# Two edits in a hybrid transformer kernel on one core: another order in the drain of the scan, and a first norm that scales all tiles in place

### What is the reference?

```python
for layer in range(DEPTH):
    m = (silu(c) @ mod_w[layer] + mod_b[layer])
    sh_a, sc_a, ga, sh_f, sc_f, gf = split(m, 6)
    h = rms_norm(x, g[0]) * (1.0 + sc_a) + sh_a        # the first norm; the same for the context
    y = mixer(h, ...)                                  # layer 0: one wide projection first
    x = x + ga * rms_norm(y, g[1])
    f = rms_norm(x, g[2]) * (1.0 + sc_f) + sh_f
    x = x + gf * rms_norm(swiglu(f, w1, w3, w2), g[3])

# layer 1, behind the scan that gives y (head by head, 64 channels each):
yn = (y - mean) * rsqrt(var + GN_EPS) * ln_w + ln_b
out = ((yn + bonus) * g) @ w_o
```

### Which lines change?

In the first norm, DVE scales all eight tiles ahead of the modulation's columns, in place of Y instead of in the ring of two; ACT reads them there. The columns and then the low planes follow.

In the drain of the scan, four tiles move (`YS` and `FIN` to the extra region, `EB` and `GTS` to `hyc`), so that what the high planes of the output projection's weights overwrite is last used by `ys` of the last group. SP waits for this `ys` instead of `z`, loads all eight weight tiles of the output projection, and only then waits for `z` and loads X back. ACT writes seven of the eight high planes of Z in the last group's round behind `gt`, once PE has passed `n_1`; DVE makes the seven low planes behind the last step of the recurrence, ahead of `cen`. PE no longer waits for `z`: it goes by the planes and the weights, and waits behind the first pass for `gt` and `f1`, which free the banks of the next two weight tiles.

```diff
         def mixout_pe(pe):
             split_first_pe(pe, mixout, SPLITS["mixout"], SPLIT_MIXOUT)
+            pe.wait_ge(act_done, AC["gt", CT - 1])
+            pe.wait_ge(dve_done, DV["f1", CT - 1])
...
         def norm_scale_dve(v, q, src, n, residual=None, split=None, gains=0, between=None,
-                           each=None):
+                           each=None, early=None):
...
-            if between:
-                between()
             v.wait_ge(rstd_ready, q + 1)
...
             for t in range(CT):
-                if residual is None and t >= 2:
+                if residual is None and t >= 2 and not early:
                     v.wait_ge(normed, NORMED_BASE[q] + t - 1)
...
-                ins = nc.vector.tensor_tensor(flat(SCL[:, t % 2, 0:n]), flat(src(t)), rstd, ALU.mult)
+                dst = early(t) if early else SCL[:, t % 2, 0:n]
+                ins = nc.vector.tensor_tensor(flat(dst), flat(src(t)), rstd, ALU.mult)
                 ins.then_inc(scaled, 1)
-                if split and t:
+                if split and t and not early:
                     lower(t - 1)
...
+            if early:
+                between()
+                for t in range(CT - 1):
+                    lower(t)
             if split:
                 lower(CT - 1)
...
-                    last = nc.scalar.activation(dest(t, s0, s1), SCL[:, t % 2, s0:s1], ACT.Identity,
+                    raw = early(t) if early else SCL[:, t % 2, :]
+                    last = nc.scalar.activation(dest(t, s0, s1), raw[:, s0:s1], ACT.Identity,
...
-        KROOT, VROOT, KA1, W2S, A2S, BLK, YB, PROD, XB, LV, RSTEP, YS, FIN, EB, GTS, G2S, G2S2 = carve(
-            ARENA[5], [2 * NCH // 2, L // TC, CT, 128, 128, 512, 512, 512, 512, 4 * TC, 2 * L, L, L, L, L, 128, 128])
-        MK, RUN = carve(EXTRA, [4 * TC, T])
+        KROOT, VROOT, KA1, W2S, A2S, BLK, YB, PROD, XB, LV, RSTEP, G2S, G2S2 = carve(
+            ARENA[5], [2 * NCH // 2, L // TC, CT, 128, 128, 512, 512, 512, 512, 4 * TC, 2 * L, 128, 128])
+        MK, RUN, YS, FIN = carve(EXTRA, [4 * TC, T, L, L])
+        EB, GTS = carve(hyc, [L, L])
...
-            sp.wait_ge(dve_done, DV["z", CT - 1])
-            sp.dma_start(X[:, :, 0:L], x_keep).then_inc(x_back, 16)
+            sp.wait_ge(pe_done, PEM["ys", CT - 1])
...
                     AC.done(nc.scalar.activation(GTS, PS[:, front_bank("cg", i) + 1, 0:L], ACT.Copy), "gt", i)
+                if i == CT - 1:
+                    act.wait_ge(pe_done, PEM["n_1", i])
+                    for k in range(CT - 1):
+                        nc.scalar.activation(ZH[:, k, :], Z[:, k, :], ACT.Copy).then_inc(input_hi, 1)
...
                 if here(i):
                     steps(i, 10)
+                if i == CT - 1:
+                    for k in range(CT - 1):
+                        v.wait_ge(input_hi, SPLIT_MIXOUT + k + 1)
+                        nc.vector.tensor_tensor(ZL[:, k, :], Z[:, k, :], ZH[:, k, :].bitcast(F32), ALU.subtract)\
+                          .then_inc(input_split, 1)
...
             dense_load(sp, mixout)
+            sp.wait_ge(dve_done, DV["z", CT - 1])
+            sp.dma_start(X[:, :, 0:L], x_keep).then_inc(x_back, 16)
             dense_load(sp, gate1)
...
-            pe.wait_ge(dve_done, DV["z", CT - 1])
             mixout_pe(pe)
...
-            for k in range(CT):
-                act.wait_ge(dve_done, DV["z", CT - 1])
-                nc.scalar.activation(ZH[:, k, :], Z[:, k, :], ACT.Copy).then_inc(input_hi, 1)
+            act.wait_ge(dve_done, DV["z", CT - 1])
+            nc.scalar.activation(ZH[:, CT - 1, :], Z[:, CT - 1, :], ACT.Copy).then_inc(input_hi, 1)
```

More of the change, by code:

```diff
@@ L524, in norm_scale_dve, with norm_shift_act @@
                 each(CT - 1)
-        def norm_shift_act(act, q, n, l, k, dest, split=None):
+        def norm_shift_act(act, q, n, l, k, dest, split=None, early=None):
             def upper(t):
@@ L2956, in _ @@
             act.wait_ge(gains_ready, 1)
-            norm_shift_act(act, 0, T, 0, 0, lambda t, s0, s1: Y[:, t, s0:s1], SPLIT[0])
+            norm_shift_act(act, 0, T, 0, 0, lambda t, s0, s1: Y[:, t, s0:s1], SPLIT[0],
+                           early=lambda t: Y[:, t, :])
             inproj_act(act)
@@ L3016, in _ @@
             inputs_dve(v)
-            norm_scale_dve(v, 0, lambda t: X[:, t, :], T, split=SPLIT[0], between=lambda: mod_cols_dve(v, 0))
+            norm_scale_dve(v, 0, lambda t: X[:, t, :], T, split=SPLIT[0], between=lambda: mod_cols_dve(v, 0),
+                           early=lambda t: Y[:, t, :])
             for i in range(2):
@@ L3034, in _ @@
             scan_dve(v)
-            for k in range(CT):
-                v.wait_ge(input_hi, SPLIT_MIXOUT + k + 1)
-                nc.vector.tensor_tensor(ZL[:, k, :], Z[:, k, :], ZH[:, k, :].bitcast(F32), ALU.subtract)\
-                  .then_inc(input_split, 1)
+            v.wait_ge(input_hi, SPLIT_MIXOUT + CT)
+            nc.vector.tensor_tensor(ZL[:, CT - 1, :], Z[:, CT - 1, :], ZH[:, CT - 1, :].bitcast(F32), ALU.subtract)\
+              .then_inc(input_split, 1)
             v.wait_ge(x_back, 16)
```

### Where does the old version spend its time?

How to read it: one execution, slowest core, us unless ns; L and a number is a source line. 1 busy time by engine, 2 the same in 40 slices (tenths; PEclk the granted TensorE clock), 3 DMA queues, 4 the chain that set the end, 5 groups by cost and what they waited for, 6 DMA issues and landing times. The chain is left out here.

```text
span 2571.5 us, 50330 instructions
## 1 busy us (share of the span) xinstructions
PE 2311.7 (90%) x22240; PEld 1932.0 (75%) x22240; DVE 944.5 (37%) x1475; ACT 666.0 (26%) x1032; POOL 857.4 (33%) x699
## 2 busy tenths in 40 slices
PE   5899976998789999999939998999999867999997
PEld 3788854555489999999907987888888745888785
DVE  4110066792220000022378215677777523000123
ACT  4110065431230000112232133444444213111112
POOL 2133200100224344334205444333333223666562
PEclk8999988998889999999959999999999968999998
DMA  5655520001112212211202343222222121332221
GB/s 219 224 194 199 218 91 17 0 1 59 40 43 64 65 57 65 65 59 59 59 27 69 115 139 83 41 41 42 42 42 41 21 83 50 98 98 91 89 98 66
DMA packets 139266, 204.06 MB, mean 79 GB/s; under 512 B 87783, under 2 KB 97511, under 8 KB 131912
## 3 DMA queue, kind: packets, MB, share of 16 engines
q1 hardware_dynamic: 139080, 201.26, 24.7%
HBM read 183.93 MB, written 17.30 MB: 78 GB/s over the span
## 5 line engine op out<-in xcount | busy, mean ns | idle before, releaser
L258 POOL CAST TMP_r<-WR 128x1024 fp32r<-128x1024 f32 x120 | 126.9, 1058 | 749.9 <-DMA WR<-in_ffn_w_dram 438.0
L277 PE MATMUL PS<-H_r,TMP_r 128*128 128x384 f32 (+1 forms) x1088 | 331.4, 360 | 13.8 <-DVE Y_r L492 13.8
L277 PE MATMUL PS<-Y_r,TMP_r 128*128 128x384 f32 (+1 forms) x1088 | 330.6, 358 | 3.7 <-DVE H_r L492 3.7
L260 POOL TENSOR_TENSOR WR_r<-WR,TMP_r 128x1024 fp32r<-128x1024 f32 x120 | 290.0, 2417 | 9.6
L415 DVE TENSOR_TENSOR P<-TMP,PS 128x768 f32 (+1 forms) x44 | 36.1, 821 | 562.7 <-PE PS L277 562.7
L277 PEld LDWEIGHTS PS<-H_r,TMP_r 128*128 128x128 f32 x1088 | 202.2, 190 | 32.4 <-DVE Y_r L492 16.2
L277 PEld LDWEIGHTS PS<-Y_r,TMP_r 128*128 128x128 f32 x1088 | 202.0, 190 | 19.3 <-DVE H_r L492 4.0
L277 PE MATMUL PS<-H_r,WR_r 128*128 128x384 f32 x736 | 192.2, 343 | 0.0
L398 ACT ACTIVATE TMP<-PS 128x768 f32<-128x768 f32 (+1 forms) x44 | 31.0, 705 | 526.3 <-PE PS L277 526.3
L588 PE MATMUL PS<-H_r,TMP_r 128*128 128x384 f32 x704 | 151.9, 338 | 3.2 <-DVE H_r L626 2.2
L277 PE MATMUL PS<-Y_r,WR_r 128*128 128x512 f32 x352 | 139.3, 396 | 0.0
(11 more groups left out here) (314 smaller groups left out, 4534.4 us busy)
## 6 DMA issues: line engine op xcount, KB each, us to landing
WR<-in_ffn_w_dram SPq DMA_DIRECT2D x88, 512.0 KB, 3.5
TMP<-in_mod_w_dram SPq DMA_DIRECT2D x40, 1024.0 KB, 4.9
WR<-in_down_dram SPq DMA_DIRECT2D x44, 512.0 KB, 3.5
WR<-in_mix_w_in_dram SPq DMA_DIRECT2D x24, 512.0 KB, 6.8
WR<-in_rw_w_rkv_dram SPq DMA_DIRECT2D x24, 512.0 KB, 4.2
P<-in_mod_w_dram SPq DMA_DIRECT2D x4, 2048.0 KB, 21.6
vkr_dram<-extra SPq DMA_DIRECT2D x16, 384.0 KB, 4.8
scan_front<-vkr_dram SPq DMA_DIRECT2D x16, 384.0 KB, 4.1
```

The costliest lines, as they stand in the source:

```text
L258: nc.gpsimd.tensor_copy(hi, raw).then_inc(weights_hi, 1)
L260: nc.gpsimd.tensor_tensor(lo, raw, hi.bitcast(F32), ALU.subtract).then_inc(weights_split, 1)
L277: last = nc.tensor.matmul(PS[:, bank + b, 0:h1 - h0], w, x[:, h0:h1], start=k + p == 0, stop=k == CT - 1 and p == 2)
```

### How fast was the old version?

| | us |
|---|---|
| median of 3 runs | 2573.28 (2570.63 to 2573.41) |
| the profiled execution | 2573.34 |
| its span, first to last instruction | 2571.5 |
| PE busy in the span | 2311.7 (90%) |
| DVE, ACT, POOL busy | 944.5, 666.0, 857.4 |

### What did the forecast say?

TensorE was taken to pace the kernel almost everywhere. From 2573.3 us, 14.2 for the drain and 5.5 for the first norm were subtracted, giving 2553.6; the range was 2548.5 to 2558.0.

### Did it help?

Change in run time: -0.85%.

| | before | after |
|---|---|---|
| median, us | 2573.35 (2570.63 to 2574.31, 4 runs) | 2549.05 (2547.48 to 2553.67, 4 runs) |
| the profiled execution | 2573.34 | 2548.80 |
| its span | 2571.5 | 2547.0 |
| PE busy in the span | 2311.7 | 2306.2 (91%) |

The ratio is 0.9915 (95% interval 0.9897 to 0.9933). The kernel became 24.3 us faster; the forecast was 19.7 us, to 2553.6.

What follows compares the result with a forecast made beforehand.

Steps and rivals of the forecast that it cites:

- Drain, first product: Drain of the scan: TensorE's first product of the output projection would come 15.1 us earlier.
- Drain, second tile: Drain: the output projection's second weight tile would come 14.2 us earlier, with 0.9 us lost to contention during GpSimd's split.
- Early planes, "gain little": Drain: making seven planes ahead of `z` gains little; planes after `z` would delay tile 0 by nothing.
- First norm, scalings and columns: First norm: eight scalings of 0.96 us end at 29.1, and the modulation's columns stay at 38.18.
- First product at 42.0, clock 8.7 us behind it: First pass of the input projection: TensorE starts 1.8 us earlier, same clock delay, pass ends at 64.1, 4.2 us earlier.
- Late modulation weights: Behind the first pass: first two transfers arrive in time; the third product starts at 70.0 instead of 75.49.
- Norm, the sum: First norm: 5.5 us gained in all, carried to the input projection's end; bounds 3 and 9.
- only the drain pays: Rival, chance 0.08: a load pacing the input projection gives back the first norm's gain; 2559.1 us.
- rival 2: Drain and first norm, chance 0.08: port contention takes more, GpSimd losing 2 us or more at the drain; 2557.8 us.
- Rival 3: Behind the first pass and in the drain, chance 0.08: clock stays up, 3 to 4 us more gained; 2550 us.
- Rival 4: Output projection, chance 0.03: TensorE's clock stays at 0.50, costing up to 37 us; 2590 us.
- Rival 5: Chance 0.03: the change does not act, the projection is held until `z` and the columns slip; 2573 us.

Runs made afterwards that it cites:

- e3: The changed kernel, but all eight high and low planes of Z are made behind `z`, as before the change; median 2549.05 us.
- e7: The changed kernel, but GpSimd holds its first subtraction until the modulation's columns are made; median 2548.11 us.
- e1: The changed kernel with the first norm as before, so the drain's edit alone; median 2552.40 us.
- e6: The changed kernel, but the third late modulation product moves behind the third weight tile, chunks 2 to 10 one place later; median 2538.57 us.
- e10: The changed kernel with the edits of e11 and the five added products of e8; median 2537.20 us.
- e11: The changed kernel with the edit of e6, and the output projection's first two weight tiles loaded at `n_1`; median 2536.50 us.
- e2: The kernel before with the first norm's edits alone, the drain as before; median 2560.19 us.
- e8: The changed kernel with five added products, their result unused, on TensorE ahead of the input projection's first pass; median 2543.33 us.

### Why was the prediction right, and where it was not?

- **Drain, first product: right.** 15.1 us was forecast, 22.95 - 7.79 = 15.16 measured. Its terms nearly held, and two small misses cancel: the first load left 0.36 us behind `ys` (0.03 taken) and was taken up 3.8 us behind its issue (4.2 taken, from the earlier trace rows). GpSimd's start to TensorE's first product took 3.61 (3.60, from the earlier trace rows).
- **Drain, second tile: term mis-sized.** The contention was put at 0.9 us; the second tile came 3.64 us behind the first, against 3.31, so 0.33. The trace shows who pays: f2 took 1.48 and `z` 2.71 (0.69 with GpSimd idle), while GpSimd lost 0.33. The Trainium skill, page "SBUF — State Buffer", section "SBUF: two separate sides", says that of two such operations the one that starts first holds the port pair to its end. The trace agrees: `z`, started 0.50 us behind GpSimd's subtraction, ended 0.54 us behind that subtraction's end (2080.35 and 2079.81). The estimate that I worked out from the rule, 2.0 us for GpSimd, charged the wrong engine. The reading of the earlier trace rows beside it was loose too: of the 3.97 us the two scalings leave 2.05, beside a subtraction of 3.10.
- **Drain, behind the second tile: left out.** The clock was up at 2082.6, 6.4 us behind the first product, where before it took 8.3 (2099.2 to 2107.5). With the smaller contention the gain in this pair of traces is 14.8 at the second tile and 15.8 at the copy, where 14.2 was forecast; 15.2 is the mean over the kernels that share the stretch.
- **Early planes, "gain little": wrong.** The step held that planes made behind `z` would come before the second weight tile. It took `z` at 9.2 us behind `ys`, give or take 2; beside the split it came at 11.9, and each plane takes longer too. In e3 the planes ended last, and TensorE started at 13.38 instead of 7.79. By its checkpoint the early planes are worth 3.5 us of the 15.2.
- **X's return: right.** It left at 2103.32. Norm 5's residual on VectorE waits for TensorE, as in the earlier trace rows, and not for X; timeline of VectorE, kernel after:

```profile
2130.51 0.69 DVE L510 TENSOR_TENSOR TMP<-Hraw,PS 128x512 f32<-128x512 f32 x1 [0.62 <-PE PS L478]
```

- **First norm, scalings and columns: half right.** The scalings took 0.88 each and were done at 28.5 (29.1 forecast). The columns were taken to stay at 38.18, and came at 40.63. Of these 2.45 us, 1.1 are the lock (1.48 instead of 0.36 for the two operations; e7 shows 0.24 without it). The other 1.3 lie ahead of it: the last modulation products ran at a granted clock of 0.59 in this trace and 1.00 in that of before, and took 3.22 instead of 1.92, so that ACT's copy of their sums started at 37.51 instead of 36.18. They took 3.64 in e1 too, which has the old norm, so the change isn't needed for it. Of the fourteen traces twelve have 3.17 to 3.64; only that of before, from which the prediction was read, and e6 have 1.92. In e6 the columns came at 38.23, as forecast, just as GpSimd's subtraction started, and their two operations took 0.34.
- **First product at 42.0, clock 8.7 us behind it: both wrong, and they cancel.** The product started at 44.83 and the clock rose 3.4 us behind it. The pass ended at 63.48, with 64.1 forecast. A right end was no proof of its steps; that the errors cancelled was luck. e6 comes nearer to the steps: product at 41.50, a wait of 1.06 us for the second weight tile, the clock up at about 48.9, 7.4 us behind the product, and the end at 62.78.
- **Late modulation weights: right.** They left at 56.56 (54.1 forecast, 64.02 before), late by as much as the columns were, the third product started at 69.50 (70.0 forecast), and the second still waited for 0.51 us, which the prediction had at nothing. That the third transfer is late next is confirmed by e6, e10 and e11.
- **Norm, the sum: term mis-sized.** 5.5 us was forecast; 5.9 us are there at the third weight tile and 7.2 at the end of the projection. Part of the rest is the clock behind the pass: it is back at 75.5 instead of 83.1, after 2.7 us of the third tile instead of 5.3, which saves half of the difference, 1.3 us. In the two traces of before and after alone the gain is 4.4 at the end of the projection, less than the means show: from 230 to 280 us, with TensorE busy throughout most of it, the granted clock was 1.00 before and 0.97 after, some 3 of 50 us at 0.50, which costs about 1.5.
- **The rest of 24.3.** 15.2 + 7.2 = 22.4, so the mis-sized terms account for 1.0 and 1.7 of the 4.6 us by which the measured gain exceeds the forecast. In the two traces the split of 24.5 is 4.4 up to the projection's end, 3.4 in the untouched stretch, 15.8 from `ys` to the copy and 0.8 behind it. The prediction has no term for the 3.4. Whether an edit has a part in it isn't shown: the kernel before has one trace, and the shortest stretch of all is that of e2, which leaves the scan as it was.

**The rivals.** That only the drain pays falls with e2. Contention was there as rival 2 says, but in the drain its price went to VectorE, off the path, and in the pass of the change TensorE does not wait for low planes behind its first product. Rival 3 held in part: the clock rose earlier, but did not stay up. Rival 4 didn't come: the clock was 0.99 from 2082.6 to 2091.0. Rival 5 falls with all runs.

### What carries over to other kernels?

When a wait is moved ahead so that two engines overlap that did not before, work out the dependent chain of the engine that loses the port, not only the one that gains the start; here the early planes, which looked like tidying, kept 3.5 us. Preparing everything that a late input does not need, and sending weights on the last use of their space instead of on the last step of the stage, paid twice in this kernel, and asking each time what is late next gave another 13.5 us. Compare edits of a few microseconds by checkpoints inside the trace, over several kernels that share the stretch, since one pair of executions can differ by more; the columns' time that this prediction read from its one trace came back in one of thirteen others.

### What was not expected of the hardware?

- Operations of 128x8 elements with two SBUF inputs were held for the rest of a 128x1024 subtraction of GpSimd: 1.48 us for two that take 0.24 beside an idle one (e7).
- The granted clock of the same instructions differs between executions: 0.59 and 1.00 in 34 to 38 us, where the last modulation products run; they took 1.92 us in two traces and 3.17 to 3.64 in twelve. In e8 it was 1.00 up to 44.8 and 0.55 in the 3.4 us behind, with 2.2 us of idle TensorE around the fall; in e10, where the same added products ran up to the pass, it was 1.00 from the start of the pass.
- The untouched stretch of some 1750 us took from 1747.2 to 1757.9 us in fourteen executions. The cause stays open.
